# Gate tiles in four buffers, head sums in banks of their own, and a selection ahead of the products

**Profiler page.** One profiled execution on the slowest core, in us unless ns is written; L12 is line 12 of the kernel. 1 busy time (PEld: TensorE's weight loads), 2 busy tenths in 40 slices (PEclk: granted clock), 3 DMA queues, 4 the chain that ended last, 5 costly groups with the idle time before them and its releaser, 6 DMA issues. The chain is left out here.

```text
span 1806.5 us, 20751 instructions
## 1 busy us (share of the span) xinstructions
PE 1643.3 (91%) x7768; PEld 1294.3 (72%) x7768; DVE 933.8 (52%) x1446; ACT 490.9 (27%) x929; POOL 1005.9 (56%) x945
## 2 busy tenths in 40 slices
PE   4999999997899879999997989999897899999995
PEld 2778888776677567778786777666574688888884
DVE  7684656696853452224455824776365643132134
ACT  2211431324231211114443512433445420010011
POOL 2857665574536356748871455132373187777771
PEclk9999999998999889999998999999899899999998
DMA  9354413231112043234543641101121022222221
GB/s 356 140 210 187 169 70 112 99 105 70 70 70 71 1 163 128 93 125 162 194 150 140 233 128 71 48 26 46 70 74 67 24 100 110 94 93 94 93 70 47
DMA packets 32695, 197.55 MB, mean 109 GB/s; under 512 B 3735, under 2 KB 7591, under 8 KB 10964
## 3 DMA queue, kind: packets, MB, share of 16 engines
q1 hardware_dynamic: 26040, 179.57, 27.4%
q10 hardware_dynamic: 5836, 14.03, 2.3%
q0 software_dynamic: 720, 2.62, 0.4%
HBM read 190.90 MB, written 7.66 MB: 110 GB/s over the span
## 5 line engine op out<-in xcount | busy, mean ns | idle before, releaser
L2560 POOL TENSOR_TENSOR b_wlo<-b_raw,b_whi 128x512 fp32r<-128x512 f32 x516 | 700.0, 1363 | 71.1 <-ACT b_whi L1546 35.6
L2554 POOL TENSOR_SCALAR b_whi<-b_raw 128x512 fp32r<-128x512 f32 x420 | 311.5, 742 | 693.9 <-PE ps L444 567.5
L442 PE MATMUL ps<-b_hhi,b_whi 128*128 128x512 f32 (+1 forms) x1112 | 446.2, 401 | 26.5 <-POOL b_wlo L2560 10.0
L443 PE MATMUL ps<-b_hlo,b_whi 128*128 128x512 f32 (+1 forms) x1112 | 437.6, 394 | 0.0
L444 PE MATMUL ps<-b_hhi,b_wlo 128*128 128x512 f32 (+1 forms) x1112 | 437.1, 393 | 0.0
L442 PEld LDWEIGHTS ps<-b_hhi,b_whi 128*128 128x128 f32 x1112 | 212.3, 191 | 88.1 <-issue 37.1
L444 PEld LDWEIGHTS ps<-b_hhi,b_wlo 128*128 128x128 f32 x1112 | 212.4, 191 | 45.2
L443 PEld LDWEIGHTS ps<-b_hlo,b_whi 128*128 128x128 f32 x1112 | 212.4, 191 | 43.0 <-issue 1.2
L442 PE MATMUL ps<-b_ahi,b_whi 128*128 128x512 f32 x432 | 177.7, 411 | 16.4 <-ACT b_arena L1292 9.5
L444 PE MATMUL ps<-b_ahi,b_wlo 128*128 128x512 f32 x432 | 172.2, 399 | 0.0
L443 PE MATMUL ps<-b_alo,b_whi 128*128 128x512 f32 x432 | 172.1, 398 | 0.0
(11 more groups left out here) (344 smaller groups left out, 2067.0 us busy)
## 6 DMA issues: line engine op xcount, KB each, us to landing
b_raw<-in_stream SPq DMA_DIRECT2D x165, 1024.0 KB, 4.8
bias_near<-bias_vectors ACTq DMA_DIRECT2D x1, 2298.0 KB
b_x<-in_xT SPq DMA_DIRECT2D x1, 2048.0 KB, 13.7
b_x<-in_xT ACTq DMA_DIRECT2D x1, 2048.0 KB, 7.8
h_tokens<-b_y ACTq DMA_DIRECT2D x1, 2048.0 KB, 11.7
b_arena<-in_cw ACTq DMA_DIRECT2D x1, 2048.0 KB, 7.3
out<-b_x SPq DMA_DIRECT2D x8, 256.0 KB, 2.0
bias_compressed<-bias_vectors ACTq DMA_DIRECT2D x1, 1024.0 KB
```

Of the source, the lines that this page charges most:

```text
L442: pe.matmul(o, ahi_, bhi_, start=start, stop=False)
L443: pe.matmul(o, ahi_, blo_, start=False, stop=False)
L2554: nc.gpsimd.tensor_scalar(whi[:, s, c], raw[:, r, c], 1.0, 1.0, ALU.mult, ALU.mult)\
L2560: nc.gpsimd.tensor_tensor(wlo[:, s, c], raw[:, r, c], whi[:, s, c].bitcast(F32), ALU.subtract)\
```

**Timings so far.**

- median of 3 runs: 1809.18 us (1805.06 to 1810.7)
- profiled execution: 1808.28 us, span 1806.5 us
- TensorE matmul busy: 1643.3 us, 91% of the span
- VectorE busy: 933.8 us, 52%
- ScalarE busy: 490.9 us, 27%
- GpSimd busy: 1005.9 us, 56%
- chain that ended last, TensorE's share: 31%
- 400 to 440 us: TensorE busy, granted clock: 30.49 of 40 us, 0.87
- 440 to 478 us: TensorE busy, granted clock: 38.00 of 38 us, 1.00

**Computes.**

```python
q = rms_norm(d_q.reshape(bsz, s, DSA_HEADS, DSA_HDIM), dsa_qnorm_g)   # 4 heads of 128
k = rms_norm(d_k.reshape(bsz, s, DSA_HEADS, DSA_HDIM), dsa_knorm_g)
...
_, top_idx = lax.top_k(score, topk)                  # 128 keys for each query
...
p = jax.nn.softmax(logits, axis=2).astype(v.dtype)   # over the chosen keys
...
up = jnp.einsum('nbse,ned->bsnd', ys, w_branch)
gate = jax.nn.sigmoid(gates.reshape(bsz, s, N_BRANCHES, D_MODEL) + b_branch_gate)
merged = jnp.sum(gate * up, axis=2)
return (merged @ w_out).astype(h.dtype)
```

**Change tried.** The second gate's tiles go to four buffers of their own, where they shared two with VectorE's product tiles; the gate tiles of a pair are evacuated ahead of the roots of the next pair of heads, and the squares of the pair after are moved too. The head sums take turns in banks 6 and 7, and no longer in the six main banks. VectorE runs rounds 8 to 15 of the third selection in one go, and the last four up products' reads behind them. A wait is added ahead of the third gate's tiles, whose buffers overlap a factor's.

```diff
+        gate2 = [ar(5760 + 512 * m, 512) for m in range(4)]
         gate3 = [ar(8192 + 512 * m, 512) for m in range(4)]
...
+            share_banks(side=[6, 7])
+
             def qk_norms(h):
-                norm_sum(("sum_dq", h), 1)
-                norm_sum(("sum_dk", h), 1)
+                norm_sum(("sum_dq", h), 1, group="side")
+                norm_sum(("sum_dk", h), 1, group="side")
...
-                    if m >= 2:
-                        act.wait_ge(sem("merged_in"), m - 1)
-                    evacuate((("gate", n), m), tmp[m % 2], "gate_read", ACT.Sigmoid, bias=col("b_gate", 8 * n + m))
+                    if m >= 4:
+                        act.wait_ge(sem("merged_in"), m - 3)
+                    evacuate((("gate", n), m), gate2[m % 4], "gate_read", ACT.Sigmoid, bias=col("b_gate", 8 * n + m))
...
             gates(1, range(2))
             qk_rstds(0)
             qk_squares(1)
+            gates(1, range(2, 4))
+            qk_squares(2)
             qk_rstds(1)
-            qk_squares(2)
-            gates(1, range(2, 4))
+            gates(1, range(4, 6))
+            qk_squares(3)
             qk_rstds(2)
-            qk_squares(3)
-            gates(1, range(4, 6))
             qk_rstds(3)
             gates(1, range(6, 8))
...
+            act.wait_ge(sem("rstd_used"), 1 + 4 + 8)
             gates(2, range(3))
             attention(jobs1, "dsa", dsa_out)
...
-                        gate = gate3[m % 4] if n == 2 else tmp[m % 2]
+                        gate = (gate2 if n == 1 else gate3)[m % 4]
...
             qk_normed(2)
             largest(3, range(8))
             qk_normed(3)
-            ups(1, range(4, 6))
-            largest(3, range(8, 12))
-            ups(1, range(6, 8))
-            largest(3, range(12, rounds))
+            largest(3, range(8, rounds))
+            ups(1, range(4, KD))
             select(3)
```

**After the run.** The edit hardly moved the run time (-0.34%).

The time went from 1809.18 us to 1803.49 us (medians of 15 runs each). The medians differ by 5.69 us. The ratio of the runs is 0.9966, with a 95% interval of 0.9956 to 0.9977: by it the kernel takes 6.2 us less, between 4.2 and 8.0. The profiled execution of the changed kernel took 1808.46 us, near the slow end of its runs (1801.05 to 1809.57), so its span must not be compared with the span of before; stretches of it can be.

What follows compares the result with a forecast made beforehand. VectorE was taken to set attention's start, with TensorE following: rounds entered about 2 us later, less waits of 9.76 and 0.9 us, made 8.7 us earlier, hence 1800.5 us, range 1796 to 1806.

Steps and rivals of the forecast that it cites:

- the 8.7 us that were forecast: Start of the first block's attention: predicted near 474.4 instead of 483.12, 8.7 us earlier in sum.
- The stall that goes: Second merge: TensorE's 9.51 us stall ahead of the third up product goes; third heads' sums come some 11 to 12 us earlier.
- The wait that comes: Fourth heads' sums: squares behind the sixth gate's evacuation cost TensorE about 5 us, perhaps 2 us more at a lower clock.
- VectorE's term: Third selection: VectorE enters its rounds about 2 us later, but no longer waits 9.76 us and 0.9 us for products.
- TensorE doesn't become the limit: Before attention: TensorE ends its third-gate products near 472, ahead of attention's start near 474.4.
- The lead carries to the end: After attention's start: what lies behind is TensorE's and moves along with the 8.7 us.

Runs made afterwards that it cites:

- the kernel without the new wait: The change with the fourth heads' squares and third heads' roots ahead of the fifth and sixth gates' evacuation, against the kernel before: 1796.54 us, ratio 0.9914.

**Why the prediction was right in its direction and its range, and where its sizes were off.**

The prediction was 1800.5 us, in a range of 1796 to 1806, with faster by over 0.3% as the likeliest outcome. Measured were 1803.49 us. By the ratio of the runs that is 6.2 us or 0.34% less than before (4.2 to 8.0 us): faster beyond doubt, but only just by over 0.3%, and the 8.7 us that were forecast lie outside the interval.

**The main cause.** VectorE sets when attention starts, and it had stood idle 9.76 us for the fifth up product, which was late because TensorE had stalled 9.51 us on a bank that ScalarE couldn't free: ScalarE sat 17.99 us in a root that waited for VectorE. With the gates evacuated ahead of that root both idle times are gone, and the stretch from VectorE's first use of a factor to attention's first row fell from 72.18 to 64.51 us. The early gates carry most of it: with VectorE's rounds put back between the products the stretch was 65.44 us, so 6.74 of the 7.67 us stayed. With the rounds moved alone, in the kernel before, it was 67.94 us, and VectorE then waited 5.98 us for TensorE, whose stall was still there. With the sums put back in the six main banks it was 65.90 us, and the stall didn't return: TensorE waited 0.92 us for a bank. The parts don't add up, because the early gates and the moved rounds remove the same idle time of VectorE. No run had the early gates alone, without the sums' own banks and the moved rounds. Nor were the four buffers tried apart from the new order. By the code they go together: with the two shared buffers the third gate's tile would wait for an up product that VectorE takes only after the roots, and these now stand behind that tile.

**The stall that goes.** The prediction had the third heads' sums 11 to 12 us earlier. Counted from the first use of a factor they came after 2.28 us instead of 14.79, 12.5 us earlier. Right, if a little more than forecast. The 0.80 us that the prediction read as the pace of the products behind the stall is the row of the first matmul alone, and such a first row shows 0.79 us at the whole clock too; the eleven behind it took 0.63 us, and the last nine 0.39. No sum rests on it.

**The wait that comes.** It was forecast that the fourth heads' squares, now behind the sixth gate's evacuation and a table load, would cost TensorE about 5 us and perhaps 2 more at a lower clock. The sixth gate's last matmul ended at 427.31 and the seventh gate began at 433.97; less the 1.31 us that the third heads' sums took (414.51 to 415.82), that is 5.35 us. Behind TensorE's idle 3.87 us the granted clock fell to 0.62 in the stretch from 428 to 437 us, and the next six matmuls took 3.00 us where those behind the third heads' sums took 1.80: 1.2 us more. Right for TensorE.

**The step that was mis-sized** is VectorE's term: it was to enter the third selection's rounds about 2 us later than before, and no row was given for the 2 us. VectorE's timeline of the kernel before, with its first use of a factor and the first round:

```profile
410.94 1.54 DVE L1989 SCALAR_TENSOR_TENSOR b_arena<-b_arena,b_cols 128x512 f32<-128x512 f32 x2
...
430.27 0.69 DVE L1996 MAX8 b_small<-b_arena 128x8 f32<-128x512 f32 x1
...
456.70 0.69 DVE L1888 TENSOR_TENSOR b_arena<-ps,b_arena 128x512 f32<-128x512 f32 x1 [0.88 <-PE ps L444]
```

The rounds began 19.33 us after the first factor before, and 22.12 us with the change (434.35 less 412.23): 2.8 us later. With the idle time that goes (9.76 and 0.88 us) this makes 7.85 us, and the stretch showed 7.67, not 8.7. What holds the rounds back is VectorE's wait for the third heads' factors (6.45 us and 0.49 us), which the prediction counted only in that net 2 us. As a price it is large: with the fourth heads' squares and the third heads' roots put ahead of the fifth and sixth gate, and the rest of the change kept, the rounds began 14.83 us after the first factor, the stretch fell by a further 8.30 us to 56.21, and the time to 1796.54 us, ratio 0.9914. The new wait took about half of what the change could have given.

**TensorE doesn't become the limit.** It was forecast to end its three products for the third gate ahead of attention's start. They ended at 473.86, and attention's first row began at 476.74 without a wait. Right.

**The lead carries to the end.** It was forecast that all behind moves along. The 7.67 us of the stretch lie in the interval of the measured 6.2 us. For the kernel without the new wait, the 15.97 us of its stretch are close to its measured 15.6 us (0.0086 of 1810.28). Single executions show it badly. In the profiled one of the change, VectorE's matching instructions are 8.96 us ahead near 1020 us and 1.05 us behind near 1449 us; between, nearly the same work ran at a lower granted clock. Two stretches of the second block (columns: length, then busy us of TensorE, its weight loads, VectorE, ScalarE, GpSimd, each with a count; granted clock; DMA share; GB/s), first before:

```profile
1110.00:1180.00 70.00, 65.77 (x438) 45.19 (x438) 54.69 (x109) 28.14 (x64) 16.35 (x16) 1.00 0.09 31
...
1330.00:1440.00 110.00, 87.93 (x435) 65.23 (x434) 64.48 (x101) 52.50 (x110) 45.35 (x44) 0.89 0.17 58
```

and after:

```profile
1110.00:1180.00 70.00, 64.70 (x421) 44.84 (x420) 55.04 (x105) 29.16 (x67) 20.21 (x20) 0.95 0.09 31
...
1330.00:1440.00 110.00, 86.92 (x426) 63.64 (x426) 65.11 (x100) 50.56 (x107) 44.39 (x43) 0.86 0.17 58
```

The granted clock was 1.00 and 0.89 before, 0.95 and 0.86 after. The change touches no instruction there. Over all runs the granted clock didn't fall: its median was 0.956 in the 15 runs of the change and 0.955 in 24 runs of the kernel before. As 15 runs of one kernel spread over 8.5 us, the loss is put down to that spread; this was not tested by itself. Whether part of the 1.5 us between 7.67 and 6.2 is a lasting loss stays open.

**What to carry to other kernels.**

When one engine's queue mixes evacuations with work that waits for a third engine, put the evacuations ahead of the work that has to wait: a full bank behind a foreign wait stalled TensorE for 9.51 us here. Don't put them ahead of work whose inputs are ready. The fourth heads' squares and the third heads' roots could have run at once (put ahead of the fifth and sixth gate, ScalarE waited 0.23 us between them), and behind these gates, with a table load between, they cost as much again as the change had won (8.30 against 7.67 us). So order such a queue by when inputs arrive, and look at what each move pushes back. Two edits that remove the same idle time don't add up, so measure each alone and each left out.

**What the runs showed of the hardware that was not expected.**

VectorE's additions of two SBUF tiles took 0.69 us while GpSimd stood still, and 0.95 to 1.65 us when they began while GpSimd was already splitting weights. VectorE's timeline of the changed kernel:

```profile
418.98 1.64 DVE L1893 TENSOR_TENSOR b_y<-b_y,b_arena 128x512 f32<-128x512 f32 x1
```

GpSimd's timeline of the same kernel:

```profile
418.79 1.29 POOL L2562 TENSOR_TENSOR b_wlo<-b_raw,b_whi 128x512 fp32r<-128x512 f32 x1
420.05 1.06 POOL L2556 TENSOR_SCALAR b_whi<-b_raw 128x512 fp32r<-128x512 f32 x1
...
427.47 0.62 POOL L2556 TENSOR_SCALAR b_whi<-b_raw 128x512 fp32r<-128x512 f32 x1 [2.58 <-PE ps L445]
```

The addition at 418.98 ends at 420.62, 0.54 us after the end of GpSimd's operation that had begun ahead of it (418.79 + 1.29 = 420.08); GpSimd's next operation took 1.06 us, against 0.62 us at 427.47 while VectorE was idle. Before the change the first three additions of this merge took 0.69 us, because TensorE's stall had left GpSimd idle for 16.55 us. The fourth began 0.05 us ahead of an operation of GpSimd, and there GpSimd's took longer, 1.80 us against 1.29 for the same form undisturbed. VectorE's row and GpSimd's row of the kernel before:

```profile
426.71 0.69 DVE L1889 TENSOR_TENSOR b_y<-b_y,b_arena 128x512 f32<-128x512 f32 x1
```

```profile
426.76 1.80 POOL L2560 TENSOR_TENSOR b_wlo<-b_raw,b_whi 128x512 fp32r<-128x512 f32 x1
```

Removing the stall moved GpSimd's work beside the additions. That cost nothing there, as VectorE had to wait for factors afterwards. With the fourth heads' squares and the third heads' roots ahead of the fifth and sixth gate, the same four additions took 0.95 to 1.65 us and VectorE waited for nothing behind them, so there their length counts. The Trainium skill (SBUF — State Buffer, Who interferes with whom) has a VectorE instruction with two SBUF inputs contend with a GpSimd instruction that reads SBUF, the later one waiting for the earlier. The trace agrees: the later of the two was the longer one both times, VectorE's with 1.64 against 0.69 us and GpSimd's with 1.80 against 1.29.
